# Attention values as the stationary operand, and reciprocal sums turned in place of the result

**Profile.** The page is one execution under the profiler, slowest core; times in us unless marked ns, Lnnn a source line. Parts: engine busy times, 40 slices in busy tenths (PEclk is TensorE's granted clock), DMA queues, the critical chain, the costliest instruction groups (busy, mean ns, idle before and its releaser), DMA issues.

```text
span 1264.8 us, 18871 instructions
## 1 busy us (share of the span) xinstructions
PE 1195.7 (95%) x7351; PEld 964.5 (76%) x7351; DVE 907.1 (72%) x1027; ACT 612.8 (48%) x688; POOL 298.6 (24%) x204
## 2 busy tenths in 40 slices
PE   4899999999998998999995999999999999999995
PEld 3788789989988998999994566666666666666663
DVE  2599656457765445227557699999999999999996
ACT  3421232234432223122223577777777777777774
POOL 1051001004432232323203022221112222222224
PEclk9899999999999998999996999999999999999998
DMA  9875528231111221254339999999999999999994
GB/s 322 284 203 177 184 68 200 68 103 41 67 34 38 72 67 59 69 182 151 103 117 335 363 382 380 385 389 381 381 381 380 379 379 380 381 381 381 381 327 177
DMA packets 156522, 301.32 MB, mean 238 GB/s; under 512 B 7059, under 2 KB 61335, under 8 KB 156466
## 3 DMA queue, kind: packets, MB, share of 16 engines
q1 hardware_dynamic: 145894, 271.23, 59.8%
q0 software_dynamic: 3872, 12.78, 4.6%
q10 hardware_dynamic: 6700, 16.51, 3.6%
HBM read 285.41 MB, written 15.08 MB: 238 GB/s over the span
## 4 chain that ended last, share of the span: by engine, by line
PE 83%; DVE 11%; ACT 2%; issue 2%; DMA 2%; POOL 1%; SPq 0%; ACTq 0%; POOLq 0%; DVEq 0%
PE bank L1598 17%; PE bank L1599 16%; PE bank L1600 16%; PE bank L1622 5%; PE bank L1624 4%; PE bank L1623 4%; PE bank L1627 4%; PE bank L1625 4%; PE bank L1626 4%; DVE fa L1122 4%; PE bank L1885 2%; DMA xg_f<-in_x_sample 1%; PE bank L1870 1%; PE bank L2112 1%; PE bank L1860 1%
## 5 line engine op out<-in xcount | busy, mean ns | idle before, releaser
L1598 PE MATMUL bank<-h2r_a,xTh 128*80 128x512 f32 x384 | 151.3, 394 | 1.2 <-DVE xTl L1514 1.2
L599 POOL TENSOR_TENSOR half<-half 1x1 f32<-1x1 f32 x33 | 67.8, 2053 | 349.0 <-DVE ye L1564 346.1
L1600 PE MATMUL bank<-h2r_a,xTl 128*80 128x512 f32 x384 | 149.5, 389 | 0.0
L959 ACT CAST h2r_a<-w_a 128x2048 fp32r<-128x2048 f32 x64 | 122.6, 1915 | 55.4 <-PE bank L1600 55.4
L528 POOL TENSOR_TENSOR lring<-wring,hring 128x2048 fp32r<-128x2048 f32 x20 | 95.7, 4786 | 164.8 <-ACT hring L670 164.8
L1599 PE MATMUL bank<-l2r_b,xTh 128*80 128x512 f32 x320 | 125.7, 393 | 0.0
L1508 DVE TENSOR_TENSOR l2r_b<-w_a,h2r_b 128x2048 fp32r<-128x2048 f32 x48 | 110.4, 2299 | 17.7 <-ACT h2r_b L959 17.7
L1122 DVE SCALAR_TENSOR_TENSOR fa<-fa,cwT 128x655 f32<-128x655 f32 x120 | 121.7, 1045 | 1.4
L1622 PE MATMUL bank<-hTh,hring 128*128 128x320 f32 x320 | 104.7, 327 | 4.2 <-DVE lring L1105 2.7
L959 ACT CAST h2r_b<-w_a 128x2048 fp32r<-128x2048 f32 x48 | 91.8, 1913 | 31.9 <-PE bank L1600 31.9
L1624 PE MATMUL bank<-hTl,hring 128*128 128x320 f32 x320 | 99.5, 311 | 0.0
(11 more groups left out here) (369 smaller groups left out, 3132.2 us busy)
## 6 DMA issues: line engine op xcount, KB each, us to landing
w_a<-in_w_e_up SPq DMA_DIRECT2D x64, 1024.0 KB, 14.3
w_b<-in_w_e_down SPq DMA_DIRECT2D x48, 1024.0 KB, 13.7
w_r<-in_w_e_gate SPq DMA_DIRECT2D x32, 1024.0 KB, 13.5
w_a<-in_w_e_gate SPq DMA_DIRECT2D x32, 1024.0 KB, 14.6
wring<-in_w_in SPq DMA_DIRECT2D x20, 1024.0 KB, 5.4
w_a<-in_w_e_down SPq DMA_DIRECT2D x16, 1024.0 KB, 14.1
fa<-in_w_ada SPq DMA_DIRECT2D x14, 1024.0 KB, 8.9
wring<-in_w_ada SPq DMA_DIRECT2D x10, 1024.0 KB, 10.8
```

Of the source, the lines that this page charges most:

```text
L959: act.copy(h2r[k % 3], w2[k]).then_inc(e_hi, 1)
L1598: pe.matmul(out, lh, rh, start=start, stop=False)
L1600: return pe.matmul(out, ll, rh, start=False, stop=stop)
```

**Starting point.**

| what | value |
|---|---|
| median of 3 runs | 1264.2 us (1263.97 to 1264.5) |
| profiled execution, its span | 1264.8 us |
| TensorE busy in the span | 1195.7 us (95%) |
| VectorE busy in the span | 907.1 us (72%) |
| chain that ended last, by engine | PE 83%, DVE 11%, ACT 2% |
| 312 to 334 us of the span: PE / DVE / ACT busy | 22.00 / 15.38 / 10.69 us |
| 312 to 334 us: granted TensorE clock | 1.00 |
| 380 to 400 us: PE busy, granted clock | 15.59 us, 0.91 |
| one gate product of 320 columns in the chain | 0.15 us |

**Reference program.**

```python
# prompt tokens: dense
s = jnp.einsum('bqhd,blhd->bhql', qi, k) * scale
pr = jax.nn.softmax(s, axis=-1)
o = jnp.einsum('bhql,blhd->bqhd', pr, v)
# latent tokens: one softmax over window keys (8 rows x 32 columns, masked, with bias) and 128 context keys
s = jnp.concatenate([s_win, s_ctx], axis=-1)
pr = jax.nn.softmax(s, axis=-1)
o = einsum(p_win, v_strip) + einsum(p_ctx, vc)
```

**Modification.** The value product has its operands exchanged: the values (128 keys by 64) are loaded into the array, each head in one half of its columns, and the turned probabilities (128 keys by 128 queries) move. Its result comes out with the head's channels on the partitions, so it needs no turn. The reciprocal sums do: VectorE takes the reciprocal of each sum repeated 64 times (128 by 128 elements for the two heads), TensorE turns that, ScalarE copies it to SBUF, and VectorE multiplies the result with it straight into `Q`. A semaphore of an early memset is also merged with another.

```diff
+                rs = place(t1, "rs", [P, P])
+                rb = place(t1, "rb", [P, P])
-                o2 = place(t1, "o2", [P, 2, P])
 # ScalarE, after the exponentials of pair it
+                if it >= 1:
+                    act.wait_ge(s_ot, it)
+                    act.copy(rb[:, :], bank[3][:, 0:P]).then_inc(s_rb, 1)
 # VectorE, start of turn it
-                    dve.wait_ge(s_ex, 2 * j + 2)
-                    link(dve.reciprocal(stat[:, 38 + c:40 + c], stat[:, 34 + c:36 + c]))
-                    dve.wait_ge(s_pv, j + 1)
-                    dve.tensor_tensor(o2[:, j % 2].rearrange("p (w d) -> p w d", w=2), bank[7][:, 0:P].rearrange("p (w d) -> p w d", w=2),
-                                      stat[:, 38 + c:40 + c].unsqueeze(2).to_broadcast([P, 2, DH]), ALU.mult).then_inc(s_on, 1)
+                    dve.wait_ge(s_pv, it - 1)
+                    dve.wait_ge(s_rb, it - 1)
+                    dve.tensor_tensor(Q[:, hc, x0:x0 + P], bank[7][:, 0:P], rb[:, :], ALU.mult).then_inc(s_at, 1)
 # VectorE, after the maxima of pair it
+                if 1 <= it <= N_PAIR:
+                    j = it - 1
+                    c = 2 * (j % 2)
+                    dve.wait_ge(s_ex, 2 * j + 2)
+                    dve.reciprocal(rs[:, :].rearrange("p (w d) -> p w d", w=2),
+                                   stat[:, 34 + c:36 + c].unsqueeze(2).to_broadcast([P, 2, DH])).then_inc(s_on, 1)
                 if it >= 2:
-                    dve.wait_ge(s_ot, j + 1)
-                    dve.tensor_copy(Q[:, hc, x0:x0 + P], bank[3][:, 0:P]).then_inc(s_at, 1)
                     conv(2 if it % 4 == 2 else 1)
 # TensorE, values(j)
                 if j >= 1:
-                    pe.wait_ge(s_on, j)
+                    pe.wait_ge(s_at, j)
+                pe.wait_ge(s_on, j + 1)
+                pe.transpose(bank[3][:, 0:P], rs[:, :], ident[:, :]).then_inc(s_ot, 1)
...
-                for w in range(2):
-                    pe.wait_ge(s_pte, 2 * j + w + 1)
...
-                        last = pe.matmul(bank[7][:, DH * w:DH * w + DH], pT[:, w, c * P:(c + 1) * P], v, start=c == 0,
-                                         stop=c == len(vals_) - 1)
+                pe.wait_ge(s_pte, 2 * j + 2)
...
+                for c, v in enumerate(vals_):
+                    for w in range(2):
+                        last = pe.matmul(bank[7][DH * w:DH * w + DH, 0:P], v[:, cols[w]], pT[:, w, c * P:(c + 1) * P],
+                                         start=c == 0, stop=c == len(vals_) - 1)
                 last.then_inc(s_pv, 1)
-
-            def turn_o(j):
-                pe.wait_ge(s_on, j + 1)
-                if j >= 1:
-                    pe.wait_ge(s_at, j)
-                pe.transpose(bank[3][:, 0:P], o2[:, j % 2], ident[:, :]).then_inc(s_ot, 1)
 # TensorE, turns and the end of them
-                if it >= 2:
-                    turn_o(it - 2)
...
-            turn_o(N_PAIR - 2)
             for _ in range(3):
                 next(steps)
             values(N_PAIR - 1)
-            for _ in range(3):
-                next(steps)
-            turn_o(N_PAIR - 1)
             run(steps)
```

More of the change, by code:

```diff
@@ L364, in trunk @@
         s_sc = sem("s_sc"); s_bm = sem("s_bm"); s_ev = sem("s_ev"); s_mx = sem("s_mx"); s_ex = sem("s_ex")
-        s_on = sem("s_on"); s_ot = sem("s_ot"); s_pt = sem("s_pt"); s_pte = sem("s_pte"); s_pv = sem("s_pv"); s_at = sem("s_at")
+        s_on = sem("s_on"); s_ot = sem("s_ot"); s_rb = sem("s_rb"); s_pt = sem("s_pt"); s_pte = sem("s_pte"); s_pv = sem("s_pv"); s_at = sem("s_at")
         s_bh = sem("s_bh"); s_bl = sem("s_bl")
@@ L373, in trunk @@
         s_aff = sem("s_aff"); s_affp = sem("s_affp"); s_idx = sem("s_idx"); s_idxp = sem("s_idxp")
-        s_route = sem("s_route"); s_va = sem("s_va"); s_gm = sem("s_gm"); s_a2 = sem("s_a2"); s_xp = sem("s_xp"); s_u0 = sem("s_u0"); s_aa = sem("s_aa"); s_pa = sem("s_pa")
+        s_route = sem("s_route"); s_va = sem("s_va"); s_gm = sem("s_gm"); s_a2 = sem("s_a2"); s_xp = sem("s_xp"); s_aa = sem("s_aa"); s_pa = sem("s_pa")
         e_w = [sem(f"e_w{i}") for i in range(12)]; s_bc2 = sem("s_bc2")
@@ L513, in _ @@
             gp.memset(half[:, :], -0.5).then_inc(s_pa, 1)
-            gp.memset(U, 0.0).then_inc(s_u0, 1)
+            gp.memset(U, 0.0).then_inc(s_z0, 1)
             gp.wait_ge(s_rpad, 1)
@@ L719, in mod_store @@
                 act.dma_start(mods_d[:, k * 256:(k + 1) * 256], modrow[k]).then_inc(s_mst[k % 4 if k < 8 else 4], 16)
-            act.wait_ge(s_u0, 1)
+            act.wait_ge(s_z0, 3)
             behind = {0: ("in", 1), 2: ("in", 3), 3: ("in", 10), 6: ("in", 11)}
@@ L852, in _ @@
                 if it == N_PAIR:
+                    act.wait_ge(s_ot, N_PAIR)
+                    act.copy(rb[:, :], bank[3][:, 0:P]).then_inc(s_rb, 1)
                     break
@@ L1275, in _ @@
                 if it >= 2:
-                    j = it - 2
-                    c = 2 * (j % 2)
-                    dve.wait_ge(s_ex, 2 * j + 2)
-                    link(dve.reciprocal(stat[:, 38 + c:40 + c], stat[:, 34 + c:36 + c]))
-                    dve.wait_ge(s_pv, j + 1)
-                    dve.tensor_tensor(o2[:, j % 2].rearrange("p (w d) -> p w d", w=2), bank[7][:, 0:P].rearrange("p (w d) -> p w d", w=2),
-                                      stat[:, 38 + c:40 + c].unsqueeze(2).to_broadcast([P, 2, DH]), ALU.mult).then_inc(s_on, 1)
+                    blk, hc = PAIRS[it - 2]
+                    x0 = 0 if blk < 0 else NP + P * blk
+                    dve.wait_ge(s_pv, it - 1)
+                    dve.wait_ge(s_rb, it - 1)
+                    dve.tensor_tensor(Q[:, hc, x0:x0 + P], bank[7][:, 0:P], rb[:, :], ALU.mult).then_inc(s_at, 1)
                 if it < N_PAIR:
@@ L1300, in _ @@
                         dve.tensor_reduce(stat[:, 30 + c:31 + c], x[:, 0:kn], AX, ALU.max, negate=True).then_inc(s_mx, 1)
+                if 1 <= it <= N_PAIR:
[4 more added lines that the diff above has]
+                                   stat[:, 34 + c:36 + c].unsqueeze(2).to_broadcast([P, 2, DH])).then_inc(s_on, 1)
                 if it >= 2:
-                    blk, hc = PAIRS[j]
-                    x0 = 0 if blk < 0 else NP + P * blk
-                    dve.wait_ge(s_ot, j + 1)
-                    dve.tensor_copy(Q[:, hc, x0:x0 + P], bank[3][:, 0:P]).then_inc(s_at, 1)
                     conv(2 if it % 4 == 2 else 1)
@@ L1879, in values @@
                     pe.wait_ge(s_vw[blk % 2], 32 * (blk // 2 + 1))
-                for w in range(2):
-                    pe.wait_ge(s_pte, 2 * j + w + 1)
-                    cols = slice(DH * (2 * hc + w), DH * (2 * hc + w) + DH)
-                    vals_ = [vp[:, cols]] if blk < 0 else [vw[:, blk % 2, 0, cols], vw[:, blk % 2, 1, cols], vc[:, cols]]
-                    for c, v in enumerate(vals_):
-                        last = pe.matmul(bank[7][:, DH * w:DH * w + DH], pT[:, w, c * P:(c + 1) * P], v, start=c == 0,
-                                         stop=c == len(vals_) - 1)
-                last.then_inc(s_pv, 1)
-            def turn_o(j):
-                pe.wait_ge(s_on, j + 1)
-                if j >= 1:
-                    pe.wait_ge(s_at, j)
-                pe.transpose(bank[3][:, 0:P], o2[:, j % 2], ident[:, :]).then_inc(s_ot, 1)
+                pe.wait_ge(s_pte, 2 * j + 2)
+                cols = [slice(DH * (2 * hc + w), DH * (2 * hc + w) + DH) for w in range(2)]
+                vals_ = [vp] if blk < 0 else [vw[:, blk % 2, 0, :], vw[:, blk % 2, 1, :], vc]
+                for c, v in enumerate(vals_):
+                    for w in range(2):
+                        last = pe.matmul(bank[7][DH * w:DH * w + DH, 0:P], v[:, cols[w]], pT[:, w, c * P:(c + 1) * P],
+                                         start=c == 0, stop=c == len(vals_) - 1)
+                last.then_inc(s_pv, 1)
             for it in range(N_PAIR):
```

**Forecast.** The prediction took TensorE to bound the kernel where the change acts. Its terms, 1 us in the 16 pairs, 0.5 us in the prompt pairs and 2.3 us at the end, gave near 4 us, so 1260.5 us, range 1256 to 1267 us.

**Effect.** Change in run time: +0.89%.

The changed kernel took 1274.5 us (median of 4 runs, 1272.19 to 1275.05), against 1264.2 us before: ratio 1.0089, 95% interval 1.0073 to 1.0104. It is slower by about 10 us.

What follows compares the result with a forecast made beforehand.

Steps and rivals of the forecast that it cites:

- The value products of a latent pair in 0.75 us: In each window pair, the twelve value instructions take 0.75 us, not 1.28 us, as column groups overlap: 0.53 us less.
- The reciprocal in 1.1 to 1.4 us: On VectorE behind the second maximum, with the values waiting: 128 elements at about 10 ns each cost 1.1 to 1.4 us.
- The line through 2 and 5 elements: VectorE reciprocals of 159 ns for 2 elements and 189 ns for 5 were taken to give about 10 ns per element.
- A turn in 5.3 to 5.4 us whatever its gate products: Each pair's turn takes 5.3 to 5.4 us, against 4.85 us for short turns and 5.73 us for long ones before.
- about 1 us won over the 16 latent pairs: Over the 16 pairs, turns of 5.3 to 5.4 us against a mean of 5.44 us win only about 1 us.
- The wait of 2.65 us at the end gone, 2.3 us won: After the last pair, the split starts about 3 us sooner, so TensorE's 2.65 us wait goes: 2.3 us in the sum.
- A gain of 0.5 us in the prompt pairs: In the four prompt pairs, shorter value products win 0.8 us, entered in the sum as 0.5 us.
- The way in which the time could end on the other side: Column halves don't overlap: values stay 1.28 us, turns take 5.9 us, 16 turns lose 8 us, about 1269 us; slower 0.13.

**Why the prediction was wrong.**

The prediction was 1260.5 us, 1256 to 1267, with slower at 0.13; the kernel took 1274.5 us.

**Main cause.** The new reciprocal on VectorE (0.94 us) pushes the convolution tap behind it past the moment at which GpSimd starts its split of a weight unit, a subtraction of 4.6 us. Tap and split both read two SBUF tensors, and the one that starts second is held until the first ends. The tap then takes 4.68 us in place of 0.9 us. This happens in all three attention turns with a split, where only one had a held tap before. TensorE waits 2.4, 3.3 and 4.1 us behind the three, where it waited 1.4 us behind the one, and in the profiled execution its clock was at the lower level for a while after each. With the taps moved out of these three turns, and nothing else altered, the changed kernel took 1258.7 us beside 1262.1 us for the kernel before (ratio 0.9974). Unaltered, in a later comparison on another chip, it took 1271.1 us beside 1264.3 us (ratio 1.0066). The quotient of the two ratios, 1.0092, puts the held taps at about 12 us, give or take 4 us by the two intervals.

The traces divide it up. From the first latent score product to the first sum of the layer norm the changed kernel took 146.9 us, and 132.1 us with the taps moved: 14.8 us for three held taps (11.3 us in a second profile of the same kernel). The kernel before took 139.6 us and, with the taps moved in the same way, 135.9 us: 3.7 us for its one. The 11.1 us between the two, 2.2 us lost in the prompt pairs and 3.8 us won by the rest of the change come to 9.5 us, where the two profiles are 9.8 us apart at the layer norm.

The page "SBUF — State Buffer" of the Trainium skill, section "Who interferes with whom", states this rule: a VectorE instruction with two SBUF inputs contends with a GpSimd instruction that reads SBUF, and "Issue order, not op shape, decides who blocks." These traces agree, with 4.68 us for the tap behind the split and 1.01 us ahead of it. The same section says that VectorE instructions with at most one SBUF input outside its two-port modes don't contend; in the trace the reciprocal ran through the split's start at its usual 0.94 us.

**Step by step.**

- The value products of a latent pair in 0.75 us in place of 1.28 us, as the two column halves overlap: nearly right, 0.81 us.
- The reciprocal in 1.1 to 1.4 us: too long. It took 0.94 us. The line through 2 and 5 elements gave 10 ns per element; from 2 to 128 elements it is (943 - 159) / 126 = 6.2 ns.
- A turn in 5.3 to 5.4 us whatever its gate products, and about 1 us won over the 16 latent pairs: right for a turn without a held tap (5.32 us). With the taps moved in both kernels, the last of the 16 came 79.8 us after the first, against 80.7 us. In the kernel as it was predicted this was the step that failed. The turn was read from one stretch of the profile in which no split ran, and what VectorE does behind the reciprocal, the tap, was put at nothing in every turn. In the changed kernel the last of the 16 came 87.5 us after the first: the two turns in that stretch behind a held tap took 8.2 us each, and the third held tap falls behind it.
- The wait of 2.65 us at the end gone, 2.3 us won: right, the wait is in no trace of the changed kernel. With the taps moved in both kernels, the stretch from the last pair's first score product to the layer norm was 2.9 us shorter. A wait of 1.7 us for VectorE's product behind it stayed, as in the kernel before (1.8 us).
- A gain of 0.5 us in the prompt pairs: wrong in sign. From the first prompt score to the first latent one it was 20.2 us, against 18.0 us before. The four value instructions of a prompt pair took 0.37 us where they had taken 0.39 us, so hardly anything was won. And ScalarE now copies the turned reciprocals ahead of issuing the loads of the window values, so these issues began at 275.84 us, behind that copy, in place of 273.70 us. They took 2.9 us in one piece, ScalarE freed the gate's bank only after them, and TensorE waited 3.2 us for that where it had waited 1.1 us. This is read from the two traces; it was not tried apart. In two more profiles of the changed kernel, one with the taps moved and one without, the clock also fell in this stretch, and it took 21.3 and 21.7 us.
- The way in which the time could end on the other side, 1269 us as the column halves fail to overlap: it did end there, and beyond, but the values took 0.81 us and not 1.28 us.

With the taps moved in both kernels the change was worth 3.8 us from the first latent pair on, about what the terms for that stretch say (1 and 2.3 us), and lost 3.0 us before it. The medians were 1.1 us apart (1258.7 and 1259.8 us), within their intervals. So the forecast gain of 4 us was too large even there, by the prompt term.

What stays open is how the 10 us divide between idle time and clock over the whole stage. The three long waits sum to 9.9 us. Over 2 us windows, (1 - clock) times the time, with the granted clock as a share of full speed, is 8.5 us against 1.7 us before, but this loss differed between two profiles of the same kernel (8.5 and 5.1 us), and so did their spans (1273.2 and 1268.8 us). The first held tap shows the price of the clock alone. In one profile the clock fell behind it, and the turn and the next took 8.21 and 6.49 us. In the other, after the same wait of 2.4 us, it stayed at 1.00, and they took 7.88 and 5.37 us. Against two free turns of 5.32 us that is 4.1 and 2.6 us.

**What to carry to other kernels.**

Before an instruction is put in front of another on VectorE, look up which GpSimd instructions run at that time. Where both read two SBUF tensors, a small shift decides which of them is long. A tap that started 0.07 us ahead of the split took 0.89 us, and one that started 0.06 us behind it took 5.20 us. So move the short ones out of the stretch, or make sure they start first. A per-pair sum from a quiet stretch doesn't hold for the turns in which another engine does its rare long piece; cost these apart. And look at what a late engine holds up. In the kernel before with an unused reciprocal added, three taps were held and TensorE waited 0.8 to 1.6 us behind each. That kernel took 5.9 us more than the kernel before with its taps moved, held taps and added reciprocals together. In the changed kernel, where the values wait for the reciprocal of the same turn, the waits were 2.4 to 4.1 us and the cost about 12 us.

**What the runs showed of the hardware.**

- A tap of 128x655 took 0.80 to 0.90 us free, 4.68 us when it started 0.58 us after a GpSimd subtraction of 4.57 us, and 5.20 us when it started 0.06 us after one. Started 0.27 us ahead, the tap took 1.01 us and the subtraction 5.13 us.
- A float32 reciprocal took 159 ns for 2 elements of the row and 943 ns for 128, 6.2 ns for each one more, while a copy of 128x128 took 0.23 us in all. Taking the reciprocal of 2 elements and copying them out took 0.16 + 0.23 us for the same result.
- Float32 products in the two column halves of the array: 12 instructions with 128x64 loaded and 128 columns moved took 0.81 us, 67 ns each. In the same turn 6 instructions with 128x128 loaded and 128 columns moved took 0.66 us, 110 ns each. Before, 12 with 128x128 loaded and 64 moved took 107 ns each. That fits an overlap of the two halves; the shorter load was not told apart from it. Four of them, in a prompt pair, took 0.37 us, 93 ns each.
- TensorE's granted clock fell to 0.50, the lower of the two levels (1.2 of 2.4 GHz), behind some of its waits and not behind others. In two profiles of the changed kernel windows of 2 us at 0.50 or 0.51 followed the waits of 3.3 and 4.1 us; behind a wait of 2.4 us the clock fell in one and stayed at 1.00 in the other. With the tap in front of the reciprocal it fell behind a wait of 1.7 us. In the kernel with the moved taps, whose longest wait from 286 us on was 1.7 us, it stayed at 1.00 from 286 to 400 us.
